# The value product moved ahead of the scores in each attention step

## The diff under test

In each step of both attentions TensorE does the value product of unit s first, then the scores of unit s+2, then the peaks of the step. The programs of the other engines are as before.

```diff
             for u in range(2):
                 scores_pe(pe, a, u)
             for s in range(a.plan.NU):
+                values_pe(pe, a, s)
                 if s + 2 < a.plan.NU:
                     scores_pe(pe, a, s + 2)
                 ring_pe(pe, a, s)
-                values_pe(pe, a, s)
```

## What the kernel has to compute

```python
def masked_softmax(s, mask):
    s = jnp.where(mask, s.astype(jnp.float32), NEG_INF)
    return jnp.where(mask, jax.nn.softmax(s, axis=-1), 0.0)

# layer 0, per block of queries qb (8 heads share each of 2 key/value groups)
s_c = jnp.einsum('bqghd,bngd->bghqn', qb, k_cmp)         # 63 compressed keys
p_c = masked_softmax(s_c, cmp_end[None, :] <= t[:, None])
o_c = jnp.einsum('bghqn,bngd->bqghd', p_c, v_cmp)
...
s_s = jnp.einsum('bqghd,bgqkd->bghqk', qb, k_s)          # selected blocks
o_s = jnp.einsum('bghqk,bgqkd->bqghd', masked_softmax(s_s, m_s), v_s)
s_w = jnp.einsum('bqghd,bkgd->bghqk', qb, k_w)           # window of 512
o_w = jnp.einsum('bghqk,bkgd->bqghd', masked_softmax(s_w, m_w), v_w)
o = gb[..., 0:1] * o_c + gb[..., 1:2] * o_s + gb[..., 2:3] * o_w

# layer 1, per block of queries
s = jnp.einsum('bqhd,bqkd->bhqk', qb, k_s)               # 256 gathered keys
p = masked_softmax(s, (sel <= t[None, :, None])[:, None])
o = jnp.einsum('bhqk,bqkd->bqhd', p, v_s)
```

## Baseline

| | before |
|---|---|
| time, median of 3 | 3436.25 us |
| time of the profiled execution | 3437.34 us |
| span in the profile | 3435.5 us |
| PE busy | 2997.5 us (87%) |
| PEld busy | 2298.4 us (67%) |
| DVE busy | 2125.0 us (62%) |
| ACT busy | 1546.1 us (45%) |
| POOL busy | 289.2 us (8%) |
| PE in the chain that ended last | 76% |
| value products (L878), layer 0, full and window branch | 162.4 and 140.4 us busy |
| exponentials (L898), layer 0 | 186.8 us busy, mean 468 ns |
| peaks on VectorE (L986), layer 0 | 148.6 us busy, mean 488 ns |

### Profiler output for the unedited kernel

How to read it: one execution, slowest core, us unless ns; L and a number is a source line. 1 busy time by engine, 2 the same in 40 slices (tenths; PEclk the granted TensorE clock), 3 DMA queues, 4 the chain that set the end, 5 groups by cost and what they waited for, 6 DMA issues and landing times.

```text
span 3435.5 us, 37874 instructions
## 1 busy us (share of the span) xinstructions
PE 2997.5 (87%) x13312; PEld 2298.4 (67%) x13312; DVE 2125.0 (62%) x3758; ACT 1546.1 (45%) x2682; POOL 289.2 (8%) x237
## 2 busy tenths in 40 slices
PE   7797999999879999999956664269998999999997
PEld 5685666666667888878844443246666788887885
DVE  6544455554267776686674679954426676667656
ACT  4342555455344444444424555425444444445443
POOL 2351000000000000000011125500010000000000
PEclk9787999999989999999978887679999999999999
DMA  5143211221323333333330001212233233333332
GB/s 163 45 107 89 51 45 42 48 45 37 121 68 92 92 99 98 92 92 98 98 100 13 25 25 56 81 30 65 60 98 90 77 99 92 99 92 98 93 112 72
DMA packets 357100, 266.22 MB, mean 77 GB/s; under 512 B 62917, under 2 KB 312839, under 8 KB 356407
## 3 DMA queue, kind: packets, MB, share of 16 engines
q1 hardware_dynamic: 355767, 261.78, 26.5%
q10 hardware_dynamic: 1152, 2.10, 0.2%
HBM read 233.47 MB, written 29.82 MB: 77 GB/s over the span
## 4 chain that ended last, share of the span: by engine, by line
PE 76%; DVE 13%; ACT 4%; issue 4%; DMA 2%; SPq 1%; POOL 0%; DVEq 0%; POOLq 0%; ACTq 0%
PE PS L476 17%; PE PS L477 17%; PE PS L478 17%; PE PS L878 10%; PE PS L801 3%; DVE m_MASK L2016 3%; PE PS L856 3%; PE PS L854 3%; PE PS L860 2%; DVE m_CAND L2009 1%; ACT m_ROT L723 1%; PE PS L1974 1%; DVE RT_b L581 1%; PE PS L630 0%; PE PS L872 0%
## 5 line engine op out<-in xcount | busy, mean ns | idle before, releaser
L476 PE MATMUL PS<-HH,WH 128*128 128x512 f32 x2160 | 862.0, 399 | 143.8 <-POOL WL L449 98.8
L477 PE MATMUL PS<-HL,WH 128*128 128x512 f32 x2160 | 854.1, 395 | 0.0
L478 PE MATMUL PS<-HH,WL 128*128 128x512 f32 x2160 | 851.8, 394 | 0.0
L476 PEld LDWEIGHTS PS<-HH,WH 128*128 128x128 f32 x2160 | 414.4, 192 | 239.9 <-issue 109.6
L477 PEld LDWEIGHTS PS<-HL,WH 128*128 128x128 f32 x2160 | 414.4, 192 | 88.3 <-issue 2.3
L478 PEld LDWEIGHTS PS<-HH,WL 128*128 128x128 f32 x2160 | 413.8, 192 | 88.3
L465 DVE TENSOR_TENSOR WL<-WR,WH 128x1024 fp32r<-128x1024 f32 x290 | 354.2, 1221 | 108.1 <-ACT WH L458 96.6
L458 ACT ACTIVATE WH<-WR 128x1024 fp32r<-128x1024 f32 x290 | 308.2, 1063 | 123.1 <-PE PS L478 89.9
L898 ACT ACTIVATE n_PX<-PS 128x512 f32<-128x512 f32 (+3 forms) x400 | 186.8, 468 | 256.5 <-PE PS L860 205.1
L986 DVE CUSTOM_DVE_ANT_0 n_JUNK<-PS,n_MZ 128x512 bf16<-128x512 f32 (+2 forms) x320 | 148.6, 488 | 134.9 <-PE PS L801 133.3
L445 POOL TENSOR_TENSOR TOUCH<-WR 128x1 f32<-128x1 f32 x45 | 11.8, 261 | 2078.9 <-PE PS L478 1081.9
(11 more groups left out here) (385 smaller groups left out, 5391.3 us busy)
## 6 DMA issues: line engine op xcount, KB each, us to landing
WR<-in_ffn_w_up SPq DMA_DIRECT2D x176, 512.0 KB, 3.8
WR<-in_ffn_w_down SPq DMA_DIRECT2D x88, 512.0 KB, 3.8
WH<-qh_save SPq DMA_DIRECT2D x64, 256.0 KB
n_RB<-r_save SPq DMA_DIRECT2D x96, 128.0 KB, 3.0
WR<-in_nsa_w_out SPq DMA_DIRECT2D x16, 512.0 KB, 4.4
WL<-ql_save SPq DMA_DIRECT2D x32, 256.0 KB
WR<-in_dsa_w_in SPq DMA_DIRECT2D x16, 512.0 KB, 4.1
WR<-in_dsa_w_out SPq DMA_DIRECT2D x16, 512.0 KB, 3.9
```

The costliest lines, as they stand in the source:

```text
L476: nc.tensor.matmul(dst, wh, xh, start=start, stop=False)
L477: nc.tensor.matmul(dst, wh, xl, start=False, stop=False)
L478: return nc.tensor.matmul(dst, wl, xh, start=False, stop=stop)
```

## On the chip

Run time went up by 1.4%.

The changed kernel took 3485.11 us (median of 4 runs, 3479.43 to 3487.5) against 3436.35 us before (4 runs, 3434.15 to 3436.62): a ratio of 1.0141, 95% interval 1.0123 to 1.0158, or 49 us more. The profiled execution took 3484.87 us.

A forecast was written before the change was run, and what follows sets the result against it. The prediction took TensorE to bound the first attention; 41 to 48 us of waits less 22.5 already there gave 18 to 26 us more. Taking 20 over 3436 us, it predicted 3456 us, range 3443 to 3470.

The forecast's parts named there:

- Where the gaps open: First attention, compressed unit, each of 16 rounds: its value product and the next unit's wait for ScalarE's now later copies.
- How long the gaps are: Around the compressed unit: about 1.8 us, then 0.75 to 1.2 us, per round; 41 to 48 us, 18 to 26 more.
- a chain of 1.95 us: At the compressed unit: exponential start, over two copies, to dependent product; after the change only that step's maxima products cover it.
- What a gap costs: TensorE's added waits at the compressed unit, taken as 20 us more, some waits on VectorE's maxima being absorbed.
- The ordinary steps: Away from the compressed unit: exponentials are ready well before use; the second attention, without such a unit, should not move.
- The named way to no slowdown: Maxima products cover the chain in most rounds: waits stay at 22 us, time at 3436 us; within 0.2% chance 0.09.

## Looking back

### Why the prediction was wrong: right gaps, but their price left out the clock

The forecast was 3456 us, within 3443 to 3470; the kernel took 3485.11 us instead of 3436.35. The main cause of the 49 us is the place of the value products (probabilities times values) around the compressed unit, the one unit of compressed keys at the end of each of the first attention's 16 rounds: with the new order in only three steps of a round the kernel took 3478.42 us, and with the new order everywhere else 3446.12 us. The loss there has two main parts, 23.7 us of added waits for ScalarE's copies and about 14 us from a TensorE clock that falls because of the idle time.

- **Where the gaps open: right.** The forecast said that ScalarE's copy of a finished PSUM bank, which its program places behind the exponential of two units on, would come later against TensorE's value products, and that only the compressed unit, which uses both banks, would feel it. The change makes TensorE wait 31.2 us for the copy ahead of the compressed products and 15.0 us for the copy ahead of the next, against 11.8 and 10.7 us.
- **How long the gaps are: right in sum.** The forecast took a chain of 1.95 us with little to cover it and 18 to 26 us of added waits; 23.7 us were added. The single gaps were 1.88 to 1.99 us ahead of the compressed products, 1.71 us at the last (1.8 forecast), and for the next product 1.76 us in even rounds (counted from 0) and at most 0.24 us in odd ones, where 0.75 to 1.2 us was forecast for all: 15.0 us in all, within the 12 to 19 forecast, but split otherwise between the rounds.
- **What a gap costs: the step that failed.** The forecast added 20 us of waits to the time before and nothing for what idle time does to the clock. In the trace after, the granted clock fell from 2.4 to 1.2 GHz eight times behind such gaps; before, it stayed at 2.4 GHz through the attention once it had risen. The second compressed product, 512 columns wide, took 1.91 instead of 1.02 us at the lower level. The half-speed time sums to 17.0 us of lost clock, an upper bound, since TensorE was idle in part of it. With extra products in the gaps, which shorten no wait, the clock stayed up, the first attention took 14.0 us less in the profile and the kernel 3470.28 us, 15 us less. The Trainium skill (TensorE: Matmul & The Clock Gate, Part 1: The HAM clock gate) says that the array runs at half rate unless recent activity releases the gate. The trace and the run with extra products agree with it.
- **The ordinary steps: priced at nothing, and wrong in the small.** The forecast said that elsewhere exponentials are ready well ahead and that the second attention would not move. With the new order in all steps except those around the compressed unit the kernel took 3446.12 us, a ratio of 1.0031 (1.0019 to 1.0042). In its profile 7.5 us lie in the two attentions and 3.3 us behind the second, where the granted clock of the last 50 us was 0.75 against 0.83. A value product one unit further on is a narrower one where a group ends at the diagonal, so there is less work between a maxima product and the transpose that waits for VectorE's result: those waits went from 5.1 to 8.1 us. That this narrowing is the reason was read from the order of the work and not tried alone; the other 4.5 us of the attentions were not traced to a line, and why the clock stood lower at the end was not tried. This cost does not simply add to the other: two rounds of the first attention without a fall of the clock took 70.7 to 70.9 us before and 71.2 to 71.4 us with the new order in the ordinary steps alone, but 74.5 to 74.7 us with it around the compressed unit alone and 74.58 us with it everywhere.
- **The named way to no slowdown did not occur.** It was that maxima products cover the chain in most rounds. They lie at the right step only in odd rounds, where they cover the second gap; the first gap is bare in every round.

The account of the profile's 47.3 us is then: 43.7 us in the first attention, of which 14.0 are the falls, 23.7 the waits for copies and 6.0 were not traced to a line; 2.5 us in the second attention; 3.2 us behind it; and 2.1 us less ahead of the first attention and between the two. A two-round period of the first attention with the clock at 1.00 throughout took 74.58 us after and 70.77 us before. Times eight this is 30.5 us, which agrees with the 29.7 us that are left of the 43.7 without the falls. So even at full clock the kernel stands at 3470.28 us, just past the top of the forecast's range: of the miss of 29 us, about 15 are the clock, about 4 a larger sum of waits, and about 11 what the forecast put at nothing.

With ScalarE's copy put ahead of the exponential, under the new TensorE order, the kernel took 3458.28 us. This removed the falls of the clock and 20.7 us of waits for copies, and gave some back by late exponentials. That more than half of the loss goes when only ScalarE's order is changed shows that the delay of the copy is the larger part of what hurts. Of the 22 us that stay, 12.1 lie in the first attention and 5.8 in the second (579.7 and 287.8 us from first to last exponential against 567.6 and 282.0). In the first, the compressed product has also lost the scores and maxima products that stood between it and the bank it waits for; how much of the 12.1 us that explains was not tried.

Open: why the clock fell at eight of the gaps and not at others of the same length. At the first compressed unit a gap of 1.99 us was followed by no fall, at the third the same gap by one. The runs of the two kernels with bare gaps at every compressed unit spread over 8 and 19 us, those of the kernels in which the clock held over 2 to 5 us, which fits a number of falls that varies. Falls were counted in one execution of each only, but the mean granted clock of every execution is known: with the new order around the compressed unit alone it was 0.931 in the fastest (3471.39 us) and 0.924 in the slowest (3490.44 us).

### What to carry to other kernels

When one engine's order is shifted by a step, look at the steps where a buffer is taken again at once, and count what stands between the release and its user on both engines; average slack says nothing about them. Price an idle gap on TensorE with what the clock may do behind it: here each added microsecond of waiting came with another 0.6 us lost to half speed (14.0 us against 23.7). If a gap can't be closed, products whose results nobody reads can keep the clock up, but the gap itself remains.

### What the hardware showed that was not expected

Gaps of only 1.88 to 1.99 us, in a stretch where TensorE is otherwise busy for nine tenths of the time, sufficed for a fall from 2.4 to 1.2 GHz. Two rounds with one short fall took 75.85 to 76.10 us against 74.58 us without, so a short fall cost 1.3 to 1.5 us. Near 581 us, where the next product had to wait 1.76 us while the clock was still low, the two rounds took 78.72 us, 4.1 us more. Gaps of 1.30 us in the kernel before were never followed by a fall in the first attention.
